# A sixth slot for the weight ring, for steps 19 to 30, in level buffers of the second mixer that are idle then

## The diff under test

`b_state` gets a slot of 2,048 columns at column 5376. The event that opens it is the last matmul of the second mixer's levels (step 18). From then on it goes round like a ring slot, until it is freed by a unit that stands at or behind K unit 30 in the stream; then it is not filled again. The level work of the first mixer, at step 33, waits until the last unit in the slot has been read. Every unit after step 18 may so come to another slot, and is loaded upon another event than before; the order of the stream stays.

```diff
+WIDE = SPARE_SLOT + SPARE
+WIDE_AT, WIDE_END = 5376, 30
...
+    if _k == LEV_STEP + B_LEVELS:
+        USED_UP.append((WIDE, ("V", B_LEVELS)))
     if _k == G_STEP + G_STEPS - 1:
         USED_UP.append((SPARE_SLOT + 1, ("G", KT - 1)))
...
-    found, fills = [], [0] * (SPARE_SLOT + SPARE)
-    for n in range(len(STREAM)):
-        slot, what = freed[n]
+    found, fills = [], [0] * (WIDE + 1)
+    for slot, what in freed:
+        if len(found) == len(STREAM):
+            break
         if slot is None:
-            assert AT[what] < n
+            assert AT[what] < len(found)
             slot = found[AT[what]][0]
+            if slot == WIDE and AT[what] >= AT[("K", WIDE_END)]:
+                continue
         found.append((slot, fills[slot], what))
         fills[slot] += 1
+    assert len(found) == len(STREAM)
...
+WIDE_LAST = [STREAM[n] for n, (slot, _, _) in enumerate(PLACES) if slot == WIDE][-1]
...
         raw += [g_flat, region_b.tensor[:, UNIT:2 * UNIT], region_a.take(UNIT), region_b.take(UNIT),
-                sc_a.rearrange("p t n -> p (t n)")]
+                sc_a.rearrange("p t n -> p (t n)"), region_b.tensor[:, WIDE_AT:WIDE_AT + UNIT]]
...
+                    elif was == "V":
+                        bank_filled(sp, ("lev", j))
...
                         dve.memset(tail_a, 1.0)
+
+                        kind, at = WIDE_LAST
+                        if kind == "M":
+                            dve.wait_ge(m_used, at + 1)
+                        else:
+                            dve.wait_ge(lo_done, 2 * at + 2)
```

More of the change, by code:

```diff
@@ L457, in build_program @@
         x_here, rows_here = [sem(f"x_here{t}") for t in range(TILES)], [sem(f"rows_here{i}") for i in range(4)]
-        raw_here = [sem(f"raw_here{i}") for i in range(SPARE_SLOT + SPARE)]
+        raw_here = [sem(f"raw_here{i}") for i in range(WIDE + 1)]
         c_here, sc_ready, sc_hi_done, sc_done = sem("c_here"), sem("sc_ready"), sem("sc_hi_done"), sem("sc_done")
```

## The computation

```python
h = rms_norm(x, norm_g) * (1 + scale) + shift          # scale, shift, gate from silu(c) @ w_ada
a_q, a_i, a_ff, a_fb, a_g, b_q, b_k, b_v, b_rf, b_rb, b_g, m_a, m_b = split(h @ w_in)
# mixer A: 16 heads of 128, forget gates from a_ff and a_fb, k = 1 - f, value a_i, both directions
o_a = bidirectional_scan(a_q, 1 - f_f, 1 - f_b, a_i, log(f_f), log(f_b), context states)
# mixer B: 4 heads, keys of 256, low-rank decay, column-major order, both directions
o_b = unorder(bidirectional_scan(order(b_q), order(b_k), order(b_k), order(b_v), ...))
y = sigmoid(m_a) * (norm_gate(o_a, a_g) @ w_pa) + sigmoid(m_b) * (norm_gate(o_b, b_g) @ w_pb)
out = rms_norm(x + gate * (y @ w_out), final_norm_g)
```

## The kernel as it stood

| | |
|---|---|
| time, median of 2 runs | 899.41 us (897.61 to 901.2) |
| the profiled execution: its time, and the span of its slowest core | 896.59 us, 894.7 us |
| spans of the 8 cores | 887.2 to 894.7 us |
| TensorE matmul busy | 782.2 us, 87% of the span |
| VectorE, ScalarE busy | 410.1 us (46%), 255.8 us (29%) |
| moved by DMA | 277.41 MB, mean 310 GB/s |
| chain that ended last | TensorE 55%, DMA 30% |
| a weight unit into `raw`, issue to landing | 11.0 us in the median, x211 |

### Its profile

How to read it: one execution, slowest core, us unless ns; L and a number is a source line. 1 busy time by engine, 2 the same in 40 slices (tenths; PEclk the granted TensorE clock), 3 DMA queues, 4 the chain that set the end, 5 groups by cost and what they waited for, 6 DMA issues and landing times.

```text
span 894.7 us, 15155 instructions; the slowest of 8 cores (887.2 to 894.7 us)
## 1 busy us (share of the span) xinstructions
PE 782.2 (87%) x5453; PEld 529.8 (59%) x5453; DVE 410.1 (46%) x944; ACT 255.8 (29%) x416; POOL 57.6 (6%) x64
## 2 busy tenths in 40 slices
PE   1475999788998989999999999999999996999764
PEld 0031566454656758778766787677778783777210
DVE  1204114234667778888534454345556547333001
ACT  2226115226666731221213222212332212111100
POOL 1000010201121200000000000000000022400000
PEclk9997999999999999999999999999999998899895
DMA  8999999999697779889898787999999998999995
GB/s 256 340 339 336 316 329 326 289 343 329 225 312 257 280 259 351 303 288 330 303 317 277 268 337 279 294 336 324 326 338 340 316 349 291 336 343 344 320 337 222
DMA packets 39208, 277.41 MB, mean 310 GB/s; under 512 B 4752, under 2 KB 5088, under 8 KB 5856
## 3 DMA queue, kind: packets, MB, share of 16 engines
q1 hardware_dynamic: 37152, 268.71, 88.0%
q10 hardware_dynamic: 720, 4.21, 1.5%
q0 software_dynamic: 1264, 3.53, 1.5%
HBM read 276.17 MB, written 0.26 MB: 309 GB/s over the span
## 4 chain that ended last, share of the span: by engine, by line
PE 55%; DMA 30%; DVE 4%; ACT 4%; issue 2%; DVEq 2%; ACTq 1%; SPq 1%; POOL 0%; POOLq 0%
DMA raw<-weights 26%; PE bank L852 11%; PE bank L680 11%; PE bank L854 10%; PE bank L855 10%; DMA raw_late<-weights 4%; PE bank L657 2%; PE bank L705 2%; PE bank L700 2%; PE bank L701 2%; PE bank L715 1%; ACT w_hi L986 1%; DVE w_lo L1247 1%; DMA cols<-cond_cols 1%; PE bank L826 1%
## 5 line engine op out<-in xcount | busy, mean ns | idle before, releaser
L852 PE MATMUL bank<-h_hi,w_hi 128*128 128x512 f32 (+1 forms) x640 | 243.8, 381 | 7.6 <-DVE w_lo L1247 7.6
L854 PE MATMUL bank<-h_lo,w_hi 128*128 128x512 f32 (+1 forms) x640 | 238.8, 373 | 0.0
L855 PE MATMUL bank<-h_hi,w_lo 128*128 128x512 f32 (+1 forms) x640 | 238.2, 372 | 0.0
L1247 DVE TENSOR_TENSOR w_lo<-raw,w_hi 128x1024 fp32r<-128x1024 f32 x76 | 91.5, 1223 | 176.7 <-ACT w_hi L986 176.3
L986 ACT ACTIVATE w_hi<-raw 128x1024 fp32r<-128x1024 f32 x76 | 78.8, 1055 | 284.2 <-DMA raw<-weights 253.2
L852 PEld LDWEIGHTS bank<-h_hi,w_hi 128*128 128x128 f32 x640 | 123.3, 193 | 34.1 <-issue 19.2
L855 PEld LDWEIGHTS bank<-h_hi,w_lo 128*128 128x128 f32 x640 | 122.2, 191 | 16.1
L854 PEld LDWEIGHTS bank<-h_lo,w_hi 128*128 128x128 f32 x640 | 122.4, 191 | 14.6
L680 PE MATMUL bank<-raw,small 128*32 128x512 f32 x256 | 43.7, 772 | 51.1 <-DMA raw<-weights 39.8
L680 PE MATMUL bank<-raw,h_own 128*32 128x512 f32 x616 | 73.3, 597 | 4.8 <-DMA raw<-weights 4.8
L680 PEld LDWEIGHTS bank<-raw,small 128*32 128x32 f32 x256 | 6.7, 120 | 77.1 <-issue 77.1
(11 more groups left out here) (259 smaller groups left out, 899.1 us busy)
## 6 DMA issues: line engine op xcount, KB each, us to landing
raw<-weights SPq DMA_DIRECT2D x211, 1024.0 KB, 11.0
b_state<-weights SPq DMA_DIRECT2D x21, 1024.0 KB, 13.0
raw_late<-weights SPq DMA_DIRECT2D x18, 1024.0 KB, 13.0
a_state<-weights SPq DMA_DIRECT2D x6, 1024.0 KB, 12.1
xs<-tokens ACTq DMA_DIRECT2D x4, 1024.0 KB, 24.9
e_state<-rows POOLq DMA_DIRECT2D x5, 256.0 KB, 7.9
e_state<-level_masks_b POOLq DMA_DIRECT2D x1, 448.0 KB, 6.9
b_state<-decay_weights POOLq DMA_DIRECT2D x6, 64.0 KB, 8.2
```

The lines of the kernel that those rows point to most:

```text
L852: pe.matmul(dst, hi, h_hi[:, kt, first_slot:SLOTS], start=n < 2 * B_TILES and i == 0 or kt == 0, stop=False)
L854: pe.matmul(dst, hi, h_lo[:, kt, first_slot:SLOTS], start=False, stop=False)
L855: mm = pe.matmul(dst, lo, h_hi[:, kt, first_slot:SLOTS], start=False, stop=n < 2 * B_TILES and i == KT // 2 - 1 or kt == KT - 1)
L1247: dve.tensor_tensor(w_lo[half][:, :], raw[slot][:, half * (UNIT // 2):(half + 1) * (UNIT // 2)], w_hi[half][:, :].bitcast(F32), ALU.subtra ...
```

## Expected

The prediction saw late-freed slots holding the DMA and TensorE near its limit between 450 and 550 us, then the DMA as the limit from 600 us. 3 us plus 1 us off 899.4 gave 895.4; it predicted 895.5 us, between 891 and 900.5.

## Timing with the edit

New time over old: 0.9954, so close to no change.

The time went from 902.7 us to 898.14 us, medians of 39 and 40 runs. The ratio is 0.9954 with a 95% interval of 0.9938 to 0.997, so the change takes off 0.46%, about 4.2 us. 4.6 us is the plain difference of the medians; the ratio leaves disturbed runs out.

The account below looks back on a forecast made before the run.

Parts of the forecast that it names:

- The stream is held by slots that come free late, not by the memory: Between 450 and 550 us, DMA busy only 0.87 then 0.70 of the time, because slots come free late.
- Three quarters of 4.05 us of TensorE's idle time, 3 us: TensorE between 450 and 550 us: the extra unit in flight removes about 3 us of its 4.05 us idle time.
- 1 us for the clock and for a stream further ahead: A further 1 us, from a clock that does not fall and a stream further ahead when the DMA becomes the limit.
- The DMA then runs full to the end and so keeps the stream's lead: After 450 to 550 us, the DMA runs full to the end and keeps its lead: 899.4 - 4 = 895.4 us.
- The lead is lost again when the slot goes: Rival, after step 30: lead lost, extra traffic lengthens landings the split awaits; time stays or grows to 901 us; no own chance.

Follow-up runs that it names:

- the early: The change with the sixth slot taken back at K unit 21 instead of 30, so for steps 19 to 21 only; ratio 0.9966 against the kernel before.
- the late: The change with the sixth slot opened only at the end of step 26 and taken back at K unit 30; ratio 0.9978 against the kernel before.
- middle part: The change with the sixth slot opened at the end of step 20 and taken back behind K unit 27; ratio 0.9965 against the kernel before.

## Review

### Why the prediction was right in its sum, and where its steps were not

**The main cause.** The time fell by 0.46% because one more weight unit may be in flight during steps 21 to 26, where a step needs 5 units of 1 MB and not 4, and most of TensorE's waits there go away. The stretch from step 19 to 34, cut at two events of GpSimd and taken as the mean of the 8 cores of one execution, took 210.75 us before and 206.26 with the change, and every core was below the fastest core of before. With the new place in use but no more units in flight it took 210.59; with a slot less than before, 259.24. So it is the number of units in flight. With the slot for the heavy steps alone the stretch took 207.74 us, on another chip. The chain that ended last shows how it happens. On core 5 before the change, the pieces around the landings in the heavy steps are:

```profile
467.23 3.61 PE bank L680 x32
471.32 14.78 DMA raw<-weights
486.39 1.85 ACTq L1076
488.44 0.49 ACT a_state L1083
489.23 0.61 ACT b_state L1170
489.97 0.63 PE bank L715 x4
...
504.69 3.61 PE bank L680 x32
508.99 14.95 DMA raw<-weights
...
542.51 3.62 PE bank L680 x32
546.73 14.76 DMA raw<-weights
```

SyncE asks for the units in the order of the stream, so it asks for the K unit of the next step only after TensorE has used the last of a step's 4 M units (32 matmuls of L680 in all) and the loads into their 4 slots are on their way. The K unit lands 14.8 us later. ScalarE, which works in the order of its program, first splits it, for 2.01 us from 486.24 on, and only then makes the copy for the second mixer's weighted sum (L1170) that TensorE's L715 waits for. In this chain such a landing comes once in every two steps; two steps take 37.5 us (504.69 - 467.23) and 37.8 us. Before the change, TensorE's waits on core 2 from 437 to 650 us were these:

```profile
PE bank L715 <- ACT b_state L1170: 4.5, 2, 3.1
PE bank L724 <- ACT b_state L1170: 1.7, 1, 1.7
PE bank L852 <- DVE w_lo L1247: 1.7, 1, 1.7
```

The numbers are us in total, times, and the longest. With the change (the copy is now L1184):

```profile
PE bank L729 <- ACT b_state L1184: 2.6, 1, 2.6
PE bank L866 <- DVE w_lo L1261: 0.4, 1, 0.4
```

The same view of core 5 shows one landing with the change, at the first of the heavy steps, and then TensorE alone:

```profile
448.42 14.90 DMA raw<-weights
...
479.70 3.57 PE bank L694 x32
499.48 3.57 PE bank L694 x32
516.01 3.57 PE bank L694 x32
535.79 3.57 PE bank L694 x32
552.32 3.57 PE bank L694 x32
```

Two steps take 36.3 us (516.01 - 479.70, and again 552.32 - 516.01), so three such pairs give an estimate of 3.5 to 4.5 us. By the plan, the K unit of the next step is asked for at the same point of the M units with the slot too, but one of the transfers ahead of it has started earlier. On core 5 ScalarE began the next split 15.4 to 16.7 us after the last matmul of a step's M units before the change, and 10.6 to 13.4 us with it.

In the mean of the 8 cores, TensorE's waits of 0.25 us and more in the stretch fall into three parts: at the split ahead of the heavy steps it went from 1.6 to 0.5 us, at the first heavy step from 2.1 to 2.5, and behind that from 2.7 to 0.5. With the slot for the heavy steps alone, no core waited behind the first heavy step for as long as 0.25 us. That the heavy steps are the place rests on these waits; the whole times of the kernels with a part of the slot (0.9966, 0.9978 and 0.9965 of the time before, for the early, the late and the middle part) are too close to each other to show it.

**"The stream is held by slots that come free late, not by the memory" held.** From 450 to 500 and from 500 to 550 us the DMA of core 6 was busy for 0.87 and 0.70 of the time; with the slot it was 0.98 and 0.83. The Trainium skill, "DMA: Bandwidth & Descriptors", section "Measured (HBM→SBUF, 128 partitions, SWDGE, issued from GpSimd)", says that a core gets about 358 GB/s when both cores of its HBM domain stream. Over long stretches the traces agree: on core 6 before the change, 50 us with the DMA busy all the time had 339 GB/s (650 to 700 us), and 262 GB/s flowed where it stood at 0.70. Over short ones they do not: between 462 and 530 us, in slices of 1.7 us, core 5 moved up to 434 GB/s, and in some slices nothing. Whether its neighbour paused just then, these rows do not tell. The slices without any transfer are what slots that come free late look like.

**"Three quarters of 4.05 us of TensorE's idle time, 3 us" came to 2.9 us, but by two errors that cancel, which is luck.** 4.05 us was one core's idle time between 450 and 550 us. In the mean of the cores the idle time there was 4.60 us, and only a third of it went (to 3.08), since the wait at the first heavy step stays (2.1 us before, 2.5 with the slot): the slot has just opened then. The rest came from outside the window I had summed, 1.16 to 0.32 us between 550 and 600 and some ahead of 450. Over the whole stretch the idle time fell from 6.43 to 3.57 us. The start was off as well: 899.4 us was the median of 2 runs, and 39 runs gave 902.7. So 895.5 us was forecast and 898.14 measured, but a gain of 4 us was forecast and 4.2 measured.

**"1 us for the clock and for a stream further ahead" has about the right size, and none of it is shown to be the stream's.** TensorE's busy time for the same work fell by 1.6 us, from 204.32 to 202.69. Summed over windows of 4 us of the stretch, the time that the granted clock stood below full speed, times the speed missing, went from 1.9 to 0.9 us in the mean of the cores, so at most 1.0 to 1.1 us of it is clock: the sum also counts time at the lower clock in which TensorE had nothing to do. Where the rest comes from, the rows do not tell. This is one execution each, with nine slowdowns on the eight cores before and four with the change. Before the change, core 2 had this stretch around a wait, with the clock in the third column from the end:

```profile
440.00:460.00 20.00, 18.35 (x118) 14.37 (x117) 9.86 (x24) 2.77 (x4) 0.00 (x0) 1.00 1.00 330
460.00:480.00 20.00, 16.94 (x99) 13.28 (x98) 6.40 (x16) 5.27 (x8) 0.00 (x0) 0.83 0.82 272
480.00:500.00 20.00, 20.00 (x139) 15.33 (x138) 10.69 (x24) 4.57 (x7) 0.54 (x1) 1.00 0.87 303
```

TensorE, granted 2.4 GHz up to there, idles 3.06 us in 460 to 480, and for a part of that window it is granted the lower level, 1.2 GHz. With a slot less in the ring, where it idled 42.88 us, its busy time grew by 12 us. The Trainium skill, "TensorE: Matmul & The Clock Gate", section "HAM oscillation — how this bites in real kernels", says that waits for DMA let the clock fall and that the next matmuls then start slow. The trace agrees: the windows with the low clock are those with the idle time. But not every wait brought one: core 7 waited 2.35 us before the change at the first heavy step and kept a granted clock of 1.00.

**"The DMA then runs full to the end and so keeps the stream's lead" is the step that failed.** It gave the right end for the wrong reason. From step 34 to the last key unit the work took 81.54 us with the change and 80.77 without, and from there to the end 163.47 and 163.16: nothing more was won behind the stretch. Core 5, in the three stretches from step 19 up to the end (busy time, clock, DMA share, GB/s), before:

```profile
440.01:650.70 210.69, 203.90 (x1320) 154.51 (x1319) 96.22 (x228) 50.41 (x75) 1.07 (x3) 0.99 0.89 305
650.70:731.73 81.03, 81.03 (x622) 61.97 (x622) 47.37 (x105) 20.03 (x27) 0.54 (x2) 1.00 0.98 332
731.73:893.80 162.07, 127.80 (x1162) 74.14 (x1160) 44.19 (x83) 18.64 (x41) 20.90 (x17) 0.87 0.92 315
```

And after:

```profile
437.73:642.18 204.45, 201.79 (x1318) 152.92 (x1317) 96.78 (x228) 51.03 (x75) 1.07 (x3) 1.00 0.91 313
642.18:723.73 81.55, 81.55 (x625) 62.41 (x624) 47.53 (x105) 20.13 (x27) 0.54 (x2) 1.00 0.97 324
723.73:888.20 164.47, 128.54 (x1162) 74.72 (x1160) 44.17 (x83) 18.63 (x41) 20.90 (x17) 0.85 0.93 312
```

From step 34 to the last key TensorE is busy for every microsecond in both kernels, and the DMA, though busy for 0.97 to 0.98, moves less with the change (324 for 332 GB/s). So TensorE sets the pace there, where the prediction had the DMA as the limit. The reading behind it, that the DMA is at 0.99 or more from 600 us on, does not hold throughout either: from 700 to 750 us it was 0.93 on core 6. Rate times length gives an estimate of 78.0 MB that core 5 still had to move at step 34 before, and 77.7 MB with the change: seen from TensorE's work, the stream stood no further ahead. What is carried to the end is TensorE's place in the work: it reaches the last key unit some 4 us earlier, counted from step 19. At the end of the chain of core 5, TensorE's M units (13.10 us) come before the last landing (31.96 us), so a TensorE that is earlier lets that load start earlier too. With the change the last landing took 35.21 us, and how much of the gain that takes back from one execution to the next stays open. With the slot opened only after the heavy steps, which gives the stream a lead and nothing else, the stretch took 210.00 us, 0.7 less than before and within the scatter of the cores.

**"The lead is lost again when the slot goes", the way to the other side, did not cost the gain.** The median landing was 12.0 us for 11.0, but with the slot for the heavy steps alone it was 10.9, so this is not shown to come from the extra unit. No wait came with it: from step 34 to the last key unit TensorE's busy time on core 5 is the whole stretch. The two later stretches took 0.8 and 0.3 us more, 1.1 us in one execution each; more than that was not given back.

### What to carry to other kernels

Size a prefetch ring by its densest stage: compare the units that a step uses there with the depth, find the event upon which the next step's first unit is asked for, and look in the chain of waits for a landing that comes back once per step or two, though the DMA is not full. A buffer that lies idle just in that stage can serve as a slot; with it taken back, the work behind took 1.1 us longer here, in one execution each. What a permanent sixth slot would bring was not measured. Measure such a gain between two events of the program and not by spans, when the same code ahead of it scatters by more than the gain.

### What the runs showed of the hardware that I had not expected

- The worth of a slot is very uneven. With the depth (how many units of the stream may be in flight or in use) raised from 5 to 6 in the heavy steps, the stretch from step 19 to 34 lost 4.5 us; with 4 it grew by 48.5 us, eleven times as much. In the chain of core 5 a landing stands in every heavy step with depth 4, in every second one with 5, and with 6 only at the first. With 4 the next step's K unit is asked for a step later than with 5; with 6 it is asked for at the same point as with 5, only with less ahead of it.
- A landing in the chain took 4.8 to 5.4 us in the heavy steps with depth 4, and 14.8 us with depth 5, for the same 1 MB: with depth 5 it stands behind the loads of a step's M units, with depth 4 it is asked for ahead of the next ones, at a DMA that had stood still on core 5. The DMA is then busy for only 0.68 of the stretch.
- From step 34 to the last key unit all eight cores took 81.54 or 81.55 us with the change, and 80.16 to 81.21 us before, though TensorE was busy all the time on core 5 in both. Why they were shorter before is open; the cut is an event that waits for VectorE, and it may itself have come late.
- The work ahead of step 19, the same in all kernels here, took 433.6 to 441.6 us in the mean of the cores from one execution to the next, more than the change is worth.
